# First block of a two-block transformer: the order of the adaLN weight loads, and two column tiles on scaled inputs

## The chip, the cores and the metric

One core of a Trainium2 chip runs the whole program: a first block with adaptive layer norm and 16 routed experts, then a second block of two layers. The metric is device time in microseconds (us), smaller is better. Before the change the median of three runs is 2663.65 us (2660.97 to 2667.44).

## The reference, cut to what matters

The change touches the head of the first block. Everything is float32; x and ctx are [1, 256, 1024].

```
sh1, sc1, gt1, sh2, sc2, gt2 = adaln(c, w_mod, b_mod)        # silu(c) @ w_mod + b_mod, six pieces of 1024
csh1, csc1, ...              = adaln(c_ctx, w_mod, b_mod)
hl = rmsnorm(x,   g_mix) * (1 + sc1)  + sh1
hc = rmsnorm(ctx, g_mix) * (1 + csc1) + csh1
w_q, w_kv, w_gm = split_in_proj(w_in)                        # w_in is [1024, 1792]
q, k, v, gated = hl @ w_q, hl @ w_kv (and hc @ w_kv), gelu(hl @ w_gm)
```

After this come attention over the keys of x and ctx, a spatial gating unit, an output projection, a router, and the experts, whose weights (16 experts of 24 MB) are the bulk of what is loaded.

Because the shift is the same for all tokens, hl @ W is (rmsnorm(x) g_mix (1 + sc1)) @ W plus the one row sh1 @ W.

## The kernel before, in words

Weights come through `ring`, 12 slots of 1 MiB in SBUF. SP issues all weight loads in the order of the program; a load into a slot that has been used waits until the semaphore `unit_done` counts the use of the slot's last unit. Units 0 to 7 are the first 2048 columns of `w_mod` in four chunks of 512 columns, two units each: chunks 0 and 1 are the shift sh1, chunks 2 and 3 the scale sc1. Units 8 to 14 are the seven blocks of 256 columns of `w_in`, and units 15 to 30 the rest of `w_mod`.

TensorE (PE) goes through a list written out by hand:

- `mod_part(m)` (L966): eight matmuls of one chunk of `w_mod`, 32 columns of output in each of four groups of partitions. The scalar engine (ACT) copies the bank out (`part_copy`, L2015), and `mod_sum(m)` (L980) sums the four groups into columns.
- `norm(0)` (L1008): transposes the normalised x into `ZT`, 1024 features on partitions, 256 tokens. `norm(1)` does it for ctx into `CT`.
- When all four chunks are summed, the vector engine (DVE) adds the bias (L2460) and makes `scaleA` = g (1 + sc) (L2464) and `scaleB` = shift (L2466). Then ACT and DVE turn `ZT` into hl, in place, even feature chunks on ACT (`affine`, L2026), odd ones on DVE (L2449).
- `column_tile(m)` (L1063), m = 0 to 7: `ZT` (`CT` for m = 3) times one 256-column block of `w_in`, 16 matmuls of 128 x 256: for each half t of the tokens, eight feature chunks. The tile's bank is copied to `PB` by ACT (`tile1`, L2061) or, for m = 1 and 3, by DVE (L2480).

The order on PE is: part 0, transposes of x, part 1, sum 0, norm(0), part 2, sum 1, part 3, sums 2 and 3, tiles 0 and 1, norm(1), tiles 2 to 5, further transposes, tiles 6 and 7, attention. Tile 3 needs `CT` after its own affine; on DVE the context's affine stands behind the copy of tile 1. ACT also issues the loads that are not weights: at the start a part of the constants, small vectors and x, and after `part_copy(3)` the context (1 MiB), the rest of the constants (1230 KB), three gains and `w_s` (L2042 to L2047).

The experts' first weights are loaded ahead into ring slots and other buffers as the first block releases them.

Of the kernel before, what the change touches and what calls it, by code (L numbers as in the profile page):

```python
# [176 lines left out]

def mod_unit(m):
    return U_MOD + 2 * m if m < 4 else U_MODB + 2 * (m - 4)
# [64 lines left out]
def build(nc, a, out, const, const_at):  # L244
    with ExitStack() as ctx:
# [263 lines left out]
        modL = BK[:, 0:256].rearrange("p (k m) -> p k m", k=KC)  # L509
        vgain = BK[:, 256:768]  # L510
# [146 lines left out]

        def tile_bank(m):
            return m - 12
# [47 lines left out]
        def _(sp):  # L707
# [61 lines left out]
            for ch in range(4):  # L769
                for half in range(2):  # L770
                    mod(ch, half)
            w_in = a["w_in"][0]
            for u in range(7):
                cols256(U_WIN + u, w_in, 256 * WIN_ORDER[u])
# [181 lines left out]
        def _(pe):  # L956
# [9 lines left out]
            def mod_part(m):  # L966
                bank = 4 + m % 2
                if m >= 2:
                    pe.wait_ge(part_copied, m - 1)
# [10 lines left out]
            def mod_sum(m):  # L980
                pe.wait_ge(part_copied, m + 1)
                for n in range(4):
                    last = mm(ps[:, 6, 8 * m + 2 * n:8 * m + 2 * n + 2], PART[m % 2][:, P * n:P * n + P], C("pick"),
                              start=True, stop=True)
                last.then_inc(modcols_full, 1)

            def mod_half(p, half):
                if p and not half:
                    pe.wait_ge(part_copied, 4 + p)
                    pe.wait_ge(modcols_out, 1 + p)  # L990
# [11 lines left out]
            def pair_sum(p):  # L1002
                pe.wait_ge(part_copied, 4 + p + 1)
# [52 lines left out]
            norm(0)  # L1056
            mod_part(2)
            mod_sum(1)
            mod_part(3)
            mod_sum(2)  # L1060
            mod_sum(3)
            pe.wait_ge(modcols_out, 1)
            def column_tile(m):  # L1063

                if m >= 4:
                    wait_tile(pe, m - 4, B1_TILE_BY, 0, 0)
                u = U_WIN + WIN_UNIT[m]
                wait_unit(pe, u)
                src = CT if m == 3 else ZT
                for t in range(TT):  # L1070
                    for k in range(KC):
                        if m in (0, 3) and t == 0:
                            pe.wait_ge((lhs_a, lhs_v)[k % 2], 4 * (m // 3) + k // 2 + 1)
                        last = mm(ps[:, 4 + m % 4, 256 * t:256 * t + 256], src[:, k, P * t:P * t + P],  # L1074
                                  slot(u)[:, 256 * k:256 * k + 256], start=(k == 0), stop=(k == KC - 1))
                last.then_inc(kv_full if m == 2 else unit_done, 1)

            column_tile(0)
            column_tile(1)
            norm(1)  # L1080
            for m in range(2, 6):
# [127 lines left out]
            pe.wait_ge(modcols_out, 5)  # L1209
# [777 lines left out]
        def _(act):  # L1987
# [27 lines left out]
            def part_copy(m):  # L2015
                wait_done(act, mod_unit(m) + 1)
                fn(PART[m % 2], ps[:, 4 + m % 2, :], ACT.Copy).then_inc(part_copied, 1)
# [21 lines left out]
            norm_out(0, ZT)  # L2039
            part_copy(2)  # L2040
            part_copy(3)
            act.dma_start(XC, a["ctx"][0].rearrange("(t p) d -> p t d", p=P)).then_inc(ctx_in, 16)  # L2042
# [5 lines left out]
            act.wait_ge(affine_set, 3)  # L2048
            act.wait_ge(norm_out_v, 2)
            affine(0, ZT)  # L2050
            act.wait_ge(ctx_in, 16)
            squares(1, XC)

# [359 lines left out]
        def _(dve):  # L2413
# [17 lines left out]

            def scaled(v, src):
# [22 lines left out]
            for b in (1, 3):  # L2455
# [3 lines left out]
            dve.wait_ge(modcols_full, 4)  # L2459
            tt(modc[:, 0:16, :], ps[:, 6, 0:32].rearrange("p (c w) -> p c w", w=2),  # L2460
               over(vcol[:, V1["b_mod"]:V1["b_mod"] + 16], 2), ALU.add).then_inc(modcols_out, 1)
# [1013 lines left out]
```

## Time and profile before

| | before |
|---|---|
| median of three runs | 2663.65 us |
| lowest, highest | 2660.97, 2667.44 us |
| span of the profiled execution | 2663.3 us |
| TensorE, VectorE, ScalarE busy | 87%, 48%, 17% |
| share of the span on the chain that ended last | PE 67%, DMA 30% |
| mean DMA rate | 260 GB/s |

The profiled execution has its span alone as a time of its own; that is 0.35 us below the median of the runs. PE, DVE, ACT, POOL and SP are the five engines; PEld is TensorE's weight load. The clock is the share of full speed that was granted to TensorE, 1.00 at 2.4 GHz and 0.50 at 1.2 GHz. The span's first 205 us are the first block up to the experts, the next 900 us the experts, the rest the second block.

### The profile page before, as it was taken

To read this page: it belongs to the slowest core of one execution; us is meant where nothing else is said; L and a number is where in the kernel's file an instruction comes from. 1 tells how busy PE (TensorE), PEld (TensorE's weight loads), DVE (VectorE), ACT (ScalarE), POOL (GpSimd) and SP (SyncE) were. 2 spreads that over 40 slices of the span, in tenths; PEclk is the share of its full clock that TensorE was granted. 3 is DMA by queue.
4 is the path that set the end of the run, shared out by engine and by line. 5 is a ranking of instruction groups with operands and counts; after the bars stand their busy time and mean duration, and the time that the engine had idled before them with its cause. 6 is when DMAs were issued, how large, how long until landed. Compare 5 with 4: busy or idle time off the path is not lost.

```text
span 2663.3 us, 34339 instructions
## 1 busy us (share of the span) xinstructions
PE 2307.3 (87%) x14091; PEld 1677.7 (63%) x14091; DVE 1267.3 (48%) x2371; ACT 462.5 (17%) x1070; POOL 53.4 (2%) x63
## 2 busy tenths in 40 slices
PE   7987666566666666799999999999999999999999
PEld 5662112111111221488898799888888897799888
DVE  1531111010011111466677678767667676688665
ACT  2321101010010100111022521110110124411110
POOL 0000000000000000100010000000000010000000
PEclk8988888888888888799999999999999999999999
DMA  9689999999999999964565255554544565355540
GB/s 361 224 316 412 428 429 428 427 428 428 429 429 427 428 428 429 388 204 162 160 175 191 95 150 168 158 173 163 180 164 162 157 176 174 89 179 161 164 168 16
DMA packets 251212, 694.61 MB, mean 261 GB/s; under 512 B 11104, under 2 KB 193744, under 8 KB 225616
## 3 DMA queue, kind: packets, MB, share of 16 engines
q1 hardware_dynamic: 248624, 688.54, 69.4%
q10 hardware_dynamic: 2464, 4.33, 0.4%
q8 instruction: 88, 1.44, 0.2%
q14 instruction: 36, 0.29, 0.0%
HBM read 691.79 MB, written 1.05 MB: 260 GB/s over the span
## 4 chain that ended last, share of the span: by engine, by line
PE 67%; DMA 30%; DVE 2%; ACT 1%; SPq 0%; issue 0%; POOL 0%; DVEq 0%
DMA ring<-in_w 29%; PE banks L1430 12%; PE banks L1633 10%; PE banks L1461 4%; PE banks L1465 4%; PE banks L1467 4%; PE banks L1468 4%; PE banks L1463 4%; PE banks L1457 4%; PE banks L1459 4%; PE banks L1851 3%; PE banks L1319 2%; PE banks L1074 2%; PE banks L1346 2%; PE banks L1195 1%; PE banks L1959 1%
## 5 line engine op out<-in xcount | busy, mean ns | idle before, releaser
L1319 PE MATMUL banks<-ring,BK 128*32 128x512 f32 x2000 | 308.2, 750 | 200.0 <-DMA ring<-in_w 192.2
L1319 PEld LDWEIGHTS banks<-ring,BK 128*32 128x32 f32 x2000 | 62.9, 124 | 428.8 <-DMA ring<-in_w 260.6
L1346 PE MATMUL banks<-ring,GB 128*32 128x512 f32 x976 | 128.1, 642 | 58.9 <-DMA ring<-in_w 46.3
L2692 DVE COPY QT<-banks 128x512 f32<-128x512 f32 x32 | 20.6, 686 | 283.8 <-PE banks L1319 283.8
L2807 DVE TENSOR_TENSOR ZP<-ZP,banks 128x512 f32<-128x512 f32 (+2 forms) x90 | 61.4, 683 | 154.0 <-PE banks L1465 132.3
L2723 DVE TENSOR_TENSOR ring<-ring 128x256 f32<-128x256 f32 (+2 forms) x169 | 121.8, 721 | 0.0
L2692 DVE COPY PB<-banks 128x512 f32<-128x512 f32 x32 | 20.6, 686 | 209.5 <-PE banks L1319 209.5
L2722 DVE TENSOR_TENSOR QT<-ring 128x256 f32<-128x256 f32 (+2 forms) x130 | 75.0, 577 | 63.6 <-PE banks L1430 63.6
L1346 PEld LDWEIGHTS banks<-ring,GB 128*32 128x32 f32 x976 | 25.7, 111 | 117.5 <-DMA ring<-in_w 62.4
L2184 ACT ACTIVATE ZP<-banks 128x256 f32<-128x256 f32 x90 | 34.2, 380 | 334.8 <-PE banks L1430 231.4
L1430 PE MATMUL banks<-ring,PB 128*128 128x256 f32 x352 | 90.3, 379 | 0.0
L2812 DVE TENSOR_TENSOR ZP<-ZP,banks 128x512 f32<-128x512 f32 (+2 forms) x90 | 61.3, 682 | 58.4 <-PE banks L1463 47.0
L1851 PE MATMUL banks<-ZT,ring 128*128 128x256 f32 x384 | 87.6, 381 | 0.1
L1457 PE MATMUL banks<-ring,ZT 128*128 128x256 f32 x352 | 84.7, 379 | 0.0
L1459 PE MATMUL banks<-ring,ZT 128*128 128x256 f32 x352 | 84.6, 379 | 0.0
L1851 PEld LDWEIGHTS banks<-ZT,ring 128*128 128x128 f32 x384 | 71.0, 190 | 12.3 <-issue 3.6
L2728 DVE TENSOR_TENSOR QT<-ring,QT 128x256 f32<-128x256 f32 (+2 forms) x130 | 75.4, 580 | 4.4
L1374 PE MATMUL banks<-BK,PB 128*128 128x256 f32 x256 | 64.7, 410 | 13.8 <-ACT PB L2167 13.8
L1374 PEld LDWEIGHTS banks<-BK,PB 128*128 128x128 f32 x256 | 51.4, 206 | 39.9 <-ACT PB L2167 32.5
L2803 DVE TENSOR_TENSOR ZP<-ZP,banks 128x512 f32<-128x512 f32 (+2 forms) x90 | 61.1, 679 | 31.5 <-PE banks L1467 22.8
L2726 DVE TENSOR_TENSOR QT<-ring,QT 128x256 f32<-128x256 f32 (+2 forms) x130 | 74.6, 574 | 0.0
L1457 PEld LDWEIGHTS banks<-ring,ZT 128*128 128x128 f32 x352 | 66.8, 190 | 9.3 <-ACT ZT L2233 0.2
(562 smaller groups left out, 4485.7 us busy)
## 6 DMA issues: line engine op xcount, KB each, us to landing
ring<-in_w SPq DMA_DIRECT2D x186, 2048.0 KB, 26.0
ring<-in_w_in SPq DMA_DIRECT2D x69, 1024.0 KB, 5.5
ring<-in_ffn_w_gate SPq DMA_DIRECT2D x44, 1024.0 KB, 5.5
ring<-in_ffn_w_up SPq DMA_DIRECT2D x44, 1024.0 KB, 8.0
ring<-in_ffn_w_down SPq DMA_DIRECT2D x44, 1024.0 KB, 5.2
ring<-in_w_mod SPq DMA_DIRECT2D x24, 1024.0 KB, 11.9
ring<-in_w_out SPq DMA_DIRECT2D x10, 1024.0 KB, 7.0
ring<-in_w_branch SPq DMA_DIRECT2D x8, 1024.0 KB, 6.7
```

The costliest lines, as they stand in the source:

```text
L1319: last = mm(ps[32 * j:32 * j + 32, 4 + b, :], XE[:, k, :], weights_in[:, 512 * b:512 * b + 512], start=(k < 4), stop=(k >= 4))
L1346: last = mm(ps[32 * j:32 * j + 32, 6 + half, :], HT[:, 2 * u + i, :], w[:, D * i + 512 * half:D * i + 512 * half + 512], start=(u < 2), st ...
L1374: last = mm(ps[:, c // 2, 256 * (c % 2):256 * (c % 2) + 256], YE[:, P * c:P * c + P], SELG, start=(first and c % 2 == 0), stop=last_one, s ...
L1430: return mm(product_out(at, j), lhs, rhs, start=(k == 0 and opens), stop=end, skip_group_check=True)
L1457: return mm(at, z[:, 2 * k, 0:P], one[:, even], **kw)
L1459: return mm(at, z[:, 2 * k + 1, 0:P], one[:, odd], **kw)
L1461: return mm(at, sums[:, 3], two[:, odd], **kw)
L1463: return mm(at, z[:, 2 * k + 1, P:T], wsum[:, 2, k, 0:w], **kw)
L1465: return mm(at, sums[:, 0], wsum[:, 0, k, 0:w], **kw)
L1633: last = mm(product_out(s, i)[:, P * c:P * c + P], w[:, P * c:P * c + P], z, start=(k == 0 and c == 0), stop=(k == chunks - 1), skip_group ...
L1851: last = mm(out, slot(n)[:, 256 * k + P * (c % 2):256 * k + P * (c % 2) + P], ZT[:, k, :], start=(k == 0), stop=(k == KC - 1))
L2723: tt(b12, b22, b12, ALU.subtract).then_inc(weights_summed, 1)
```

## The change

The scale chunks of `w_mod` are loaded and multiplied first (`MOD_ORDER`), then the first two blocks of `w_in`, then the shift chunks. DVE makes the scale columns as soon as the first two sums are there; ACT and DVE write a scaled copy `ZS` of the normalised x, and column tiles 0 and 1 are computed from it. Their half tiles stand between the shift's parts on PE. When the shift is there, `ZT` becomes hl as before and serves tiles 2 and 4 to 7. The shift's share of tiles 0 and 1 is added later: `shift_rows` multiplies the shift (in the first of 32 columns of `SHB`, zeros in the others) with both `w_in` blocks, 16 matmuls of 32 x 256 in bank 7; ACT copies the bank to `SHW`; `add_shift(m)` multiplies a matrix of ones with `SHW` into the tile's open bank, which adds the row to every token, two matmuls a tile. The context's load is issued earlier, the constants' and gains' after the third part's copy, and the copy of the fourth part on ACT stands behind the squares of the context.

```
+MOD_ORDER = (2, 3, 0, 1)
+SCALED = 2
 def mod_unit(m):
-    return U_MOD + 2 * m if m < 4 else U_MODB + 2 * (m - 4)
+    return U_MOD + 2 * MOD_ORDER.index(m)
...
+        ZS = ZP[:, 2048:4096].rearrange("p (c t) -> p c t", c=KC)
+        SHB = PBf[:, 4096:4352].rearrange("p (c m) -> p c m", c=KC)
+        SHW = PBf[:, 4352:4864]
...
+            w_in = a["w_in"][0]
+            for ch in MOD_ORDER[0:2]:
                 for half in range(2):
                     mod(ch, half)
-            for u in range(7):
+            for u in range(SCALED):
+                cols256(U_WIN + u, w_in, 256 * WIN_ORDER[u])
+            for ch in MOD_ORDER[2:4]:
+                for half in range(2):
+                    mod(ch, half)
+            for u in range(SCALED, 7):
                 cols256(U_WIN + u, w_in, 256 * WIN_ORDER[u])
...
+            def shift_rows():
+                pe.wait_ge(affine_set, 4)
+                for k in range(KC):
+                    for u in range(SCALED):
+                        j = k % 4
+                        last = mm(ps[32 * j:32 * j + 32, 7, 256 * u:256 * u + 256], SHB[:, k, :],
+                                  slot(U_WIN + u)[:, 256 * k:256 * k + 256], start=(k < 4 and u == 0), stop=(k >= 4),
+                                  skip_group_check=True)
+                last.then_inc(modcols_full, 1)
+            def add_shift(m):
+                pe.wait_ge(const_in, 32)
+                pe.wait_ge(part_copied, 5)
+                for t in range(TT):
+                    last = mm(ps[:, 4 + m, 256 * t:256 * t + 256], ones, SHW[:, 256 * m:256 * m + 256],
+                              start=False, stop=True, skip_group_check=True)
+                last.then_inc(unit_done, 1)
+            column_half(0, 0)
+            column_half(0, 1)
             mod_part(2)
-            mod_sum(1)
+            column_half(1, 0)
             mod_part(3)
             mod_sum(2)
+            column_half(1, 1)
             mod_sum(3)
-            column_tile(0)
-            column_tile(1)
+            column_half(2, 0)
+            shift_rows()
             norm(1)
-            for m in range(2, 6):
+            column_half(2, 1).then_inc(kv_full, 1)
+            for m in range(SCALED):
+                add_shift(m)
+            for m in range(3, 6):
                 column_tile(m)
...
             norm_out(0, ZT)
+            for c in range(0, KC, 2):
+                fn(ZS[:, c, :], ZT[:, c, :], ACT.Copy, scale=scaleA[:, 0, c:c + 1]).then_inc(lhs_a, 1)
+            act.dma_start(XC, ...)
             part_copy(2)
-            part_copy(3)
-            act.dma_start(XC, ...)
             act.dma_start(cst[:, P + 2:], const[:, P + 2:]).then_inc(const_in, 16)
...
             squares(1, XC)
+            part_copy(3)
+            act.wait_ge(affine_set, 3)
+            affine(0, ZT)
+            act.wait_ge(modcols_full, 5)
+            fn(SHW, ps[:, 7, :], ACT.Copy).then_inc(part_copied, 1)
...
+            for c in range(1, KC, 2):
+                ts(ZS[:, c, :], ZT[:, c, :], scaleA[:, 0, c:c + 1], None, ALU.mult).then_inc(lhs_v, 1)
+            first_columns(0, 4)
             copy(scaleB[:, 0:2, :], modc[:, 0:8, :].rearrange("p c w -> p w c")).then_inc(affine_set, 1)
             affine(0, ZT)
+            own.settle()
+            copy(SHB[:, :, 0], scaleB[:, 0, :]).then_inc(affine_set, 1)
             scaled(1, XC)
```

`column_half(m, t)` is the half t of `column_tile(m)`, on `ZS` where m is 0 or 1. The counts of the semaphores behind it are raised by one.

PE, before, from the last part to the first tiles (L975 `mod_part`, L983 `mod_sum`, L1074 `column_tile`, L1019 `norm`):

```order
L975 MATMUL banks<-ring,BK 32x512 [waits unit_landed6,part_copied]
L975 MATMUL banks<-ring,BK 32x512 [waits unit_landed7]
L983 MATMUL banks<-cst,GB 128x2 [waits part_copied]
L983 MATMUL banks<-cst,KCV 128x2 [waits part_copied]
L1074 MATMUL banks<-ring,ZT 128x256 [waits affine_out_scalar,unit_landed8,modcols_out]
```

PE, with the change, from the first half tile to tile 3 (L1087 the half tiles, L991 `mod_part`, L1000 `mod_sum`, L1103 `shift_rows`, L1036 `norm`, L1113 `add_shift`):

```order
L1087 MATMUL banks<-ring,ZP 128x256 x8
L991 MATMUL banks<-ring,BK 32x512 [waits unit_landed4,norm_out_vector,norm_out_scalar]
L1087 MATMUL banks<-ring,ZP 128x256 x7
L991 MATMUL banks<-ring,BK 32x512 [waits unit_landed6]
L991 MATMUL banks<-ring,BK 32x512 [waits unit_landed7]
L1087 MATMUL banks<-ring,ZP 128x256 x8
L1087 MATMUL banks<-ring,ZT 128x256 [waits affine_out_scalar,unit_landed10]
L1103 MATMUL banks<-ring,PB 32x256 x15
L1036 MATMUL banks<-cst,ZP 128x128 x15
L1087 MATMUL banks<-ring,ZT 128x256 x8
L1113 MATMUL banks<-PB,cst 128x256 [waits part_copied,constants_and_paired_rows_in]
L1087 MATMUL banks<-ring,YT 128x256 [waits affine_out_scalar,unit_landed10]
```

The half tiles of tiles 0 and 1 now stand ahead of and between the shift's two parts; the last part is followed by one half tile, and only half of tile 2 stands between the context's transposes and the two additions.

DVE, with the change, from the shift's columns to the context's affine (L2507 `affine`, L2537 the copy into `SHB`, L2548 the copies of tiles 1 and 3, L2502 the copies of `norm(1)`):

```order
L2533 COPY small<-RB 128x16 [waits modcols_out]
L2507 TENSOR_SCALAR ZT<-ZT,small 128x256 [waits affine_set]
L2537 COPY PB<-small 128x8 [waits vector_steps]
L2493 TENSOR_SCALAR ZP<-QT,small 128x1024 [waits norm_rstd]
L2548 COPY PB<-banks 128x2x256 [waits unit_done,rows_in]
L2502 COPY YT<-banks 128x512 [waits norm_turned] x2
L2507 TENSOR_SCALAR YT<-YT,small 128x256 [waits norm_out_vector,norm_out_scalar]
L2548 COPY PB<-banks 128x2x256 [waits unit_done]
```

The copy of tile 1 keeps its place ahead of the context's copies and affine, and its count is now raised by `add_shift(1)`.

## Rows read from the trace of the kernel before

**Rows 1.** The chain that ended last, 29 to 82 us and at 246: start, us, what.

```profile
29.04 1.93 PE banks L975 x8
30.97 3.52 PE banks L983 x16
34.51 0.20 DVE RB L2460
35.10 0.61 ACT ZT L2026
35.85 16.91 PE banks L1074 x64
52.76 1.75 PE banks L1019 x16
54.51 27.63 PE banks L1074 x128
...
245.65 32.46 DMA ring<-in_w
```

**Rows 2.** Windows: us, busy by engine (instructions), granted clock (PEclk), DMA share, GB/s.

```profile
26.00:28.00 2.00, 0.24 (x4) 0.00 (x0) 0.00 (x0) 0.00 (x0) 0.00 (x0) 1.00 1.02 363
...
40.00:42.00 2.00, 2.00 (x7) 1.61 (x6) 0.00 (x0) 1.48 (x4) 0.36 (x2) 0.59 0.94 380
...
105.00:110.00 5.00, 3.53 (x20) 1.97 (x24) 3.97 (x7) 0.60 (x1) 0.00 (x0) 0.66 0.01 3
...
80.00:100.00 20.00, 20.00 (x106) 16.90 (x105) 11.17 (x20) 5.48 (x11) 1.21 (x2) 1.00 0.39 125
...
140.00:160.00 20.00, 19.52 (x133) 13.49 (x132) 5.18 (x11) 4.89 (x11) 0.00 (x0) 1.00 0.77 292
...
220.00:240.00 20.00, 16.65 (x136) 7.11 (x140) 4.62 (x10) 4.32 (x6) 0.00 (x0) 1.00 1.01 430
```

**Rows 3.** Timeline of PE, 16 to 107 us (a matmul is two instructions).

```profile
16.06 1.95 PE L975 MATMUL banks<-ring,BK 128*32 128x512 f32 x16
...
20.89 1.07 PE L975 MATMUL banks<-ring,BK 128*32 128x512 f32 x8
...
23.37 1.05 PE L983 MATMUL banks<-cst,KCV 128*128 128x2 f32 x8
...
61.25 7.07 PE L1074 MATMUL banks<-ring,YT 128*128 128x256 f32 x32
...
106.47 1.92 PE L1133 MATMUL banks<-cst,ZP 128*128 128x128 f32 x8 [2.27 <-DVE ZP L2573]
```

**Rows 4.** Timeline of ACT and its queue, 31 to 40 us.

```profile
31.04 0.39 ACTq L2042 DMA_DIRECT2D QT<-in_ctx  x1
...
35.10 2.08 ACT L2026 ACTIVATE ZT<-ZT,small 128x256 f32<-128x256 f32 x4 [3.47 <-DVE small L2466]
39.29 1.06 ACT L2003 ACTIVATE ZP<-QT 128x1024 f32<-128x1024 f32 x1 [2.11 <-DMA QT<-in_ctx]
```

**Rows 5.** DMA queues from the start to 29.1 and to 34 us, then from 34 to 42: packets, MB, share.

```profile
q1 hardware_dynamic: 4939, 9.12, 86.8%
...
q1 hardware_dynamic: 6639, 10.83, 90.2%
q10 hardware_dynamic: 576, 1.16, 9.0%
...
q10 hardware_dynamic: 430, 2.34, 72.9%
q1 hardware_dynamic: 821, 0.82, 31.1%
```

**Rows 6.** The chain at 231 us, eight 32-column matmuls of 256 at full clock.

```profile
230.93 0.86 PE banks L1280 x16
```

**Rows 7.** Timeline of DVE, 52 to 57 us.

```profile
52.87 0.69 DVE L2480 COPY PB<-banks 128x512 f32<-128x512 f32 x1 [8.88 <-PE banks L1074]
53.67 0.69 DVE L2444 COPY YT<-banks 128x512 f32<-128x512 f32 x1
...
55.34 1.38 DVE L2449 TENSOR_SCALAR YT<-YT,small 128x256 f32<-128x256 f32 x4
```

More of the change, by code:

```diff
@@ L978, in mod_part, with mod_sum @@
                         last.then_inc(unit_done, 1)
[L980 to L981 removed]
+            def mod_sum(i):
+                m = MOD_ORDER[i]
+                pe.wait_ge(part_copied, i + 1)
                 for n in range(4):
[L983 removed]
+                    last = mm(ps[:, 6, 8 * m + 2 * n:8 * m + 2 * n + 2], PART[i % 2][:, P * n:P * n + P], C("pick"),
                               start=True, stop=True)
@@ L1056, in _, with column_half @@
             norm(0)
+            mod_sum(1)
+            def column_half(m, t):
+                if m >= 4 and t == 0:
+                    wait_tile(pe, m - 4, B1_TILE_BY, 0, 0)
+                u = U_WIN + WIN_UNIT[m]
+                if t == 0:
+                    wait_unit(pe, u)
+                src = CT if m == 3 else ZS if m < SCALED else ZT
+                for k in range(KC):
+                    if m in (0, 2, 3) and t == 0:
+                        pe.wait_ge((lhs_a, lhs_v)[k % 2], 4 * (0, 0, 1, 2)[m] + k // 2 + 1)
+                    last = mm(ps[:, 4 + m % 4, 256 * t:256 * t + 256], src[:, k, P * t:P * t + P],
+                              slot(u)[:, 256 * k:256 * k + 256], start=(k == 0 and (t == 0 or m >= SCALED)),
+                              stop=(k == KC - 1), skip_group_check=m < SCALED)
+                return last
@@ new lines, in column_tile @@
+            def column_tile(m):
+                column_half(m, 0)
+                column_half(m, 1).then_inc(kv_full if m == 2 else unit_done, 1)
+            def shift_rows():
+                pe.wait_ge(affine_set, 4)
+                for k in range(KC):
+                    for u in range(SCALED):
[4 more added lines that the diff above has]
+                last.then_inc(modcols_full, 1)
@@ L1059, in _ @@
             mod_part(3)
             mod_sum(2)
+            column_half(1, 1)
             mod_sum(3)
[L1062 to L1076, printed above, removed]
@@ L2013, in norm_out, with part_copy @@
                     fn(dst[:, 2 * b:2 * b + 2, :], whole(b), ACT.Copy).then_inc(norm_out_a, 1)
-            def part_copy(m):
-                wait_done(act, mod_unit(m) + 1)
-                fn(PART[m % 2], ps[:, 4 + m % 2, :], ACT.Copy).then_inc(part_copied, 1)
+            def part_copy(i):
+                wait_done(act, mod_unit(MOD_ORDER[i]) + 1)
+                fn(PART[i % 2], ps[:, mod_bank(i), :], ACT.Copy).then_inc(part_copied, 1)
             def pair_copy(p):
@@ L2430, in _ @@
             copy(modL[:, :, 16:32], over(cs[:, 8:16], 16)).then_inc(mod_lhs, 1)
+            own(nc.vector.memset(SHB, 0.0))
             def scaled(v, src):
@@ L2457, in _, with first_columns @@
             norm_out(0, ZT)
-            dve.wait_ge(modcols_full, 4)
-            tt(modc[:, 0:16, :], ps[:, 6, 0:32].rearrange("p (c w) -> p c w", w=2),
-               over(vcol[:, V1["b_mod"]:V1["b_mod"] + 16], 2), ALU.add).then_inc(modcols_out, 1)
-            dve.wait_ge(modcols_out, 1)
+            def first_columns(c, full):
+                dve.wait_ge(modcols_full, full)
+                tt(modc[:, c:c + 8, :], ps[:, 6, 2 * c:2 * c + 16].rearrange("p (c w) -> p c w", w=2),
+                   over(vcol[:, V1["b_mod"] + c:V1["b_mod"] + c + 8], 2), ALU.add).then_inc(modcols_out, 1)
+                dve.wait_ge(modcols_out, full // 2)
+            first_columns(8, 2)
             for w in range(2):
```

41 lines of the change are left out of this document (22 added, 19 removed).

## The prediction, made before the changed kernel ran

> **What bounds the kernel now.** I read the chain of waits first, then the windows, then the timelines of the three engines around the change. The chain [rows 1] shows that up to 29.04 us the program waits for the eighth unit of `w_mod`; from there PE is the chain almost without a break until tile 5 ends at 82 us, with only the bias, the columns and the first affine (34.5 to 35.85) in between. From 246 us on the chain has waits for the ring's loads. The windows [rows 2] show why a gain or loss at the head should live on all the same: at 80 to 100 us the DMA engines are 0.39 busy and at 140 to 160 us 0.77, so there the loads wait for PE to release slots, and only from 220 us (1.01, 430 GB/s) do they run without a gap. The experts' stream is a fixed number of bytes behind the PE chain; what moves tile 3 moves the end, close to one for one.
>
> So the question is when tile 3, the first piece that is alike in both kernels, starts. Before, it starts at 61.25 us [rows 3].
>
> **Part by part, on PE.** Units: a column tile is 7.07 us [rows 3], a half tile 3.5; a part is 1.95, one unit of it 1.07, a sum 1.05 [rows 3]; a norm 1.75 [rows 1].
>
> *What is removed.* Before, PE does little between 20.9 and 35.85 us: two parts and three sums, waiting for units; at 26 to 28 us it is busy for 0.24 of 2 us, then the clock falls to 0.50 and is back at full speed only within 40 to 42 us [rows 2]. That low stretch shows in the chain: tiles 0 and 1 take 16.91 us [rows 1] where two tiles at full clock take 14.1, and a part and two sums take 5.45 where they would take some 2.9. Tiles 0 and 1 now fill that time.
>
> *First tile.* norm(0) ends at 20.9 as before (the next part starts there [rows 3]), sum 1 follows to 22.0, the scale columns need about 0.6 (34.51 to 35.10 [rows 1]), the first chunk 0.6 more: the first half tile starts at 23.2. ACT's four chunks take 2.08 [rows 4], less than the eight matmuls they feed. Its `w_in` unit is the fifth load of the queue and in by then. Tile 0 ends at 30.3, part 2 at 32.2, half of tile 1 at 35.8.
>
> *Last part.* It waits for the tenth unit of the queue, where before it was the eighth. Unit 8 was seen as landed at 29.04 [rows 1], when SP's queue had moved 9.12 MB [rows 5]: 0.7 MB more than eight units of 1.05. The tenth then needs 11.2 MB on that queue, with 1.16 MB for the early loads and 1.05 MB for the context, which now goes ahead of it: 13.4 MB. By 34 us 11.99 MB had moved [rows 5]; at about 0.38 MB a us the sum is there at 37.7. The constants begin near 37 (issued after part 2's copy, about 33; the context's took 8.2 us from issue at 31.04 to its use at 39.29 [rows 4], and brought 2.34 MB with what follows it between 34 and 42 us) and take a part: I say 38.5. Bounds: 36.5 and 41.
>
> *To tile 2.* Second unit of the part to 39.6, sum 2 to 40.6, half of tile 1 to 44.2, sum 3 to 45.2, columns and affine 1.35 as before (34.49 to 35.85 [rows 1]): half of tile 2 starts at 46.5 and ends at 50.1. The squares of the context on ACT, ahead of part 3's copy, are hidden: the context is in at about 33, they take some 2 us.
>
> *Added.* `shift_rows`: 16 matmuls of 256 with 32 output columns. The trace has no row where two in sequence have the same column group, as here (k then u). Lower bound: eight such matmuls that rotate through four groups take 0.86 [rows 6], so 1.7. Upper: no overlap, 0.44 each as in a tile, 7.1. I take half the upper, 3.5, since each neighbouring pair shares a group and the pairs do not. It ends at 53.6. The Trainium skill (TensorE: Matmul & The Clock Gate, Part 3) says that outputs at different 32-partition positions run concurrently, in program order; it has no price for pairs in one group. By its full packing the term would be the lower bound.
>
> norm(1) to 55.3 (ctx is scaled by 49), the other half of tile 2 to 58.9. `add_shift` is 4 matmuls of 256, 1.8 at a tile's rate; `SHW` (one ACT copy, 0.6) was ready before. It ends at 60.6.
>
> *A new wait.* Before, tile 1 is copied at 52.87, the context's copies follow at 53.67 and its affine at 55.34 [rows 7], all under tile 2. Now the copy of tile 1 on DVE waits for `add_shift(1)`, and the context's copies and affine are queued behind it; PE's next work is tile 3, which needs them. From 52.87 to the affine's start are 2.47 us, 0.25 of them waits for the transposes, and ACT's first chunk is 0.6 [rows 1]: PE stands for 2.9 us. Tile 3 starts at 63.5: **2.3 us later** than before.
>
> *Clock.* A wait of 2.27 us on PE at 104 us [rows 3] was followed by a low stretch: 0.66 over 105 to 110 us [rows 2], so 0.34 times 5, or 1.7 us of work, is lost. The new waits are about 1.8, 1.3 and 2.9 us; before, one such low stretch lies in the same time and is already in the 61.25. I add 1.0 for one new one at better than even odds. Both ends: 0 and 3.4.
>
> *Costs nothing.* The memset of `SHB` lies on DVE while it waits for the root of x's squares. `unit_done` for units 8 and 9 now comes at 59.7 and 60.6 rather than 44 and 52.8, so SP's loads of units 20 and 21 are released later. The twenty units before them and ACT's 4.3 MB are 25 MB, which at 0.36 to 0.39 MB a us keep the engines busy to beyond 65 us. If this cover were gone, these units have until attention, behind the row at 106 us [rows 3]. Tiles 4 to 7 and their copies keep their order.
>
> Sum: +2.3 and +1.0 is **+3.3 us** on the profiled span of 2663.3; the median of the runs stands 0.35 above it. I forecast 2666.8.
>
> **Rivals.**
>
> 1. *The constants starve SP's queue: slower.* Between 34 and 42 us, with the context and the constants on ACT's queue, SP's queue moved 0.82 MB in 8 us, a tenth of a MB a us, against 0.36 before [rows 5]. If the constants start while the tenth unit's last packets are under way, it lands at 41 rather than 38.5; and the eleventh (tile 2's) needs another 1.05 MB, which with 3.7 us of constants and then gains at half the rate is in at 45 to 49, where PE wants it at 46.5. That is 2.5 to 5 more: +6 to +8, 2671. It decides if the tenth unit is later than 39. For: the measured ratio. Against: before the tenth come 2 KB rows, which held more of the bandwidth than the 1 KB ones of `w_in`. The Trainium skill (DMA: Bandwidth & Descriptors, Queues, rings and completion order) says that each DMA engine takes turns between queues packet by packet; taken strictly, 1 KB against packets of 4 KB and more is the fifth or less that the row shows, and it speaks against a change that brings ACT's loads ahead of needed weights. The trace agrees: 821 packets took 0.82 MB, 430 took 2.34.
>
> 2. *All new costs at their low ends: slightly faster.* Shift rows 1.7, the tenth unit at 37, no low clock: tile 3 at 60.2, 1.0 earlier: 2662.6.
>
> 3. *The head does not count.* If the loads from 110 us on were already the limit, 2 or 3 us at the head would be lost in the ring: no change, 2663.6. Against it: the share of 0.77 at 140 to 160 us [rows 2].
>
> 4. *Faster beyond noise.* Only if tile 3 starts before 56 us. The extra PE work (5.3) and the wait (2.9) would have to vanish while the idle and low-clock time of before (5 to 8 us) is recovered whole. I see no mechanism for it.
>
> **How the numbers follow.** Forecast case 0.47, rival 1 0.25, rival 2 0.13, rival 3 0.09, rival 4 0.06. What can be told from no change here is about 0.2%, 5.3 us: below 2658.3 or above 2669.0. The forecast case (2663 to 2670) gives same 0.41, slower 0.06; rival 1 same 0.06, slower 0.19; rivals 2 and 3 same 0.20, faster 0.02; rival 4 faster 0.06. That is faster 0.08, same 0.67, slower 0.25. The range reaches from the low end of rival 2 with the runs' own spread, 2659.5, to rival 1's time and a little more, 2673.
>
> **What would show it.** In the changed profile: the first half tile near 23 us at full clock; a wait of PE for a unit of `w_mod` that ends near 38.5 (a later end is rival 1); `shift_rows` between 1.7 and 7 us long; PE idle some 2.9 us ahead of tile 3, released by ACT or DVE from `YT`; tile 3 at 63 to 65 us; and the first wait of the chain for the experts' loads, at 245.65 before [rows 1], later by the same amount. I am wrong if tile 3 starts before 61, or if it moves and the end does not.

## The result, and the profile after

| | before | with the change |
|---|---|---|
| median of 21 runs | 2663.72 us | 2668.82 us |
| lowest, highest | 2660.07, 2667.69 us | 2663.53, 2677.25 us |
| ratio | | 1.0018, 95% interval 1.0012 to 1.0024 |
| span of the profiled execution | 2663.3 us | 2663.2 us |

The change makes the kernel 5.1 us slower at the median. It also widens the times: 7.6 us from lowest to highest before, 13.7 after. A time is not a span: wherever the record has both for one execution, the time is 1.7 to 1.9 us longer. The profiled execution of the changed kernel took 2665.04 us with a span of 2663.2, one of the short ones. The span of 2663.3 in the first profile of before therefore stands for a time of about 2665.1 us (an estimate from that difference), 1.4 above the median and not 0.35 below it. So this pair compares a short execution of the changed kernel with a longer than usual one of the old kernel, and shows no loss. It took more profiles to find the loss. Here is the first one.

The chain of waits after, 20 to 60 us (start, us, what); it answers to [rows 1]:

```profile
19.88 18.69 DMA ring<-in_w_mod
...
38.61 1.06 PE banks L991 x8
39.67 0.98 PE banks L1000 x8
40.66 3.56 PE banks L1087 x16
44.22 0.80 PE banks L1000 x8
45.04 0.19 DVE RB L2519
...
45.46 0.61 ACT ZT L2076
...
46.20 3.69 PE banks L1087 x16
49.90 1.90 PE banks L1103 x32
51.80 1.90 PE banks L1036 x16
53.69 3.46 PE banks L1087 x16
57.15 1.74 PE banks L1113 x8
```

The head now waits for `w_mod` until 38.61 us instead of 29.04, and from there the path is the one the prediction wrote down: last part, sum, half of tile 1, sum, columns and affine, half of tile 2, `shift_rows` (L1103), norm(1) (L1036), the other half, `add_shift` (L1113). The timeline of PE shows what stands before and behind; it answers to [rows 3]:

```profile
22.95 7.14 PE L1087 MATMUL banks<-ring,ZP 128*128 128x256 f32 x32 [1.10 <-ACT ZP L2094]
...
38.61 1.06 PE L991 MATMUL banks<-ring,BK 128*32 128x512 f32 x8 [1.12 <-DMA ring<-in_w_mod]
...
46.20 3.69 PE L1087 MATMUL banks<-ring,ZT 128*128 128x256 f32 x16 [1.20 <-ACT ZT L2076]
49.83 1.97 PE L1103 MATMUL banks<-ring,PB 128*32 128x256 f32 x32
...
61.70 8.83 PE L1087 MATMUL banks<-ring,YT 128*128 128x256 f32 x32 [2.83 <-ACT YT L2076]
```

Tile 0 starts at 22.95 us at full clock (in the kernel before at 35.85, with the clock at 0.50), so the computation of tiles 0 and 1 did move into the wait for `w_mod`. But tile 3 starts at 61.70, 0.45 later than before, and takes 8.83 us instead of 7.07: the clock went low behind the wait of 2.83 us. DVE and ACT show where that wait is from; the rows answer to [rows 7] and [rows 4]:

```profile
58.98 0.69 DVE L2548 COPY PB<-banks 128x512 f32<-128x512 f32 x1 [10.74 <-PE banks L1113]
59.59 1.28 DVE L2502 COPY YT<-banks 128x512 f32<-128x512 f32 x2
60.98 1.38 DVE L2507 TENSOR_SCALAR YT<-YT,small 128x256 f32<-128x256 f32 x4
```

```profile
22.31 0.46 ACTq L2095 DMA_DIRECT2D QT<-in_ctx  x1
...
32.92 0.35 ACTq L2097 DMA_DIRECT2D cst<-in_constants  x1
...
39.74 0.60 ACT L2067 ACTIVATE KCV<-banks 128x512 f32<-128x512 f32 x1 [2.24 <-PE banks L991]
```

DVE stood for 10.74 us until `add_shift(1)` had finished tile 1; only then came the context's copies, ready since 53.7 us. The windows, against [rows 2]: the DMA engines again have room at 80 to 160 us and none at 220 to 240.

```profile
60.00:65.00 5.00, 3.29 (x9) 2.70 (x10) 2.25 (x6) 2.55 (x5) 0.00 (x0) 0.73 1.05 387
...
80.00:100.00 20.00, 20.00 (x107) 17.81 (x106) 12.71 (x21) 4.10 (x9) 1.50 (x3) 1.00 0.44 144
140.00:160.00 20.00, 19.40 (x132) 12.76 (x133) 6.36 (x12) 5.79 (x13) 0.00 (x0) 1.00 0.78 297
...
220.00:240.00 20.00, 16.03 (x138) 6.19 (x131) 4.74 (x9) 4.85 (x6) 0.00 (x0) 1.00 1.01 429
```

The prediction also named the chain's first wait for the experts' loads as a sign. It begins at 248.62 us, against 245.65 before: 3.0 later, so the delay of the head is still there at 249 us. The two spans end alike all the same; the rest of the program differs by about 3 us between these two executions, and no run shows where. In the other two profiles of the change that wait begins at 253.54 and 257.20 us, in the second profile of before at 245.10.

Three theories were tested. A: whatever delays tile 3 delays the end, and the wait ahead of tile 3 is the change's main loss. B: the constants' load meets the needed units of `w_mod` and makes the head vary. C: short waits of PE at the head bring the low clock, by an amount that is drawn anew in each run, in both kernels.

### The profile page after: what moved, and what is told of

Same layout as the page of the kernel before. It is cut to its first block, busy times and chain, and to the rows that moved or that the text cites. A ratio compares the mean times of both kernels' runs of the same rounds, so it can differ in the third digit from the quotient of the medians.

```text
span 2663.2 us, 34433 instructions
## 1 busy us (share of the span) xinstructions
PE 2304.0 (87%) x14131; PEld 1675.3 (63%) x14131; DVE 1267.9 (48%) x2378; ACT 463.3 (17%) x1075; POOL 53.4 (2%) x63
## 3 DMA queue, kind: packets, MB, share of 16 engines
HBM read 691.79 MB, written 1.05 MB: 260 GB/s over the span
## 4 chain that ended last, share of the span: by engine, by line
PE 66%; DMA 30%; DVE 2%; SPq 1%; ACT 1%; issue 0%; POOL 0%; DVEq 0%; ACTq 0%
DMA ring<-in_w 29%; PE banks L1480 12%; PE banks L1683 10%; PE banks L1515 4%; PE banks L1517 4%; PE banks L1513 4%; PE banks L1518 4%; PE banks L1511 4%; PE banks L1507 4%; PE banks L1509 4%; PE banks L1901 3%; PE banks L1369 2%; PE banks L1087 2%; PE banks L1396 2%; PE banks L1245 1%; PE banks L2009 1%
## 5 line engine op out<-in xcount | busy, mean ns | idle before, releaser
L1424 PE MATMUL banks<-BK,PB 128*128 128x256 f32 x256 | 66.7, 419 | 13.7 <-ACT PB L2223 13.7
```

What stands on the lines that cost most here:

```text
L1424: last = mm(ps[:, c // 2, 256 * (c % 2):256 * (c % 2) + 256], YE[:, P * c:P * c + P], SELG, start=(first and c % 2 == 0), stop=last_one, s ...
```

## Experiments

All but one were timed in turn with the kernel before, in three groups, each on a chip of its own. The first group has the second set of the change, the context first, the constants late and the known delay. The second has the two together, the filler ahead of tile 3 and the kernel before with fillers. The third has the third set of the change and the other fillers. The kernel before had medians of 2662.57, 2662.68 and 2662.44 us there (32, 29 and 27 runs). A ratio is always to the kernel before on the same chip, with its 95% interval.

### The kernels as they are: how much one profile says

The changed kernel was profiled and timed twice more, and the kernel before was profiled once more.

> The changed kernel once more, for a second profile and a second set of times. Theory A (the head's delay arrives at the end): tile 3 starts 0.5 us and ends 2.2 us later than before, as in the first profile, and the median is 2.2 to 5 us above the kernel before. Theory B (the head varies from run to run, because the constants' load meets the needed weights): the wait for the last unit of w_mod or for tile 2's unit of w_in is longer in this profile than the 1.12 and 0 us of the first, and tile 3 starts at 64 us or later.

Measured: median 2668.03 us (2661.78 to 2676.89), ratio 1.0021 (1.0009 to 1.0034). Its profile is as theory B had it: the last unit of `w_mod` landed at 39.31 us behind a wait of 2.06 us (1.12 in the first profile), and tile 3 started at 65.71, not at 61.7. Tile 2's unit of `w_in` was not late.

> The changed kernel a third time, beside its variants on one chip. Theory C (low clock drawn anew): tile 3 ends between 70 and 75 us, always behind a wait of 2.83 us and always at the low clock at first, and the median is 4 to 6 us above before. If tile 3 runs at full clock in this profile, the claim that the wait always brings the low clock falls.

Measured: median 2668.88 us (2665.14 to 2677.06), ratio 1.0026 (1.0014 to 1.0037). This profile caught one of the long executions: 2677.06 us. Tile 3 ended at 78.2 us, later than the 70 to 75 that were expected, and the median is 6.4 above before, not 4 to 6.

> The kernel before once more, for a second profile. Theory C (how long the clock stays low at the head is drawn anew in each run, in both kernels): tile 3 starts at 57.5 to 61.5 us, not at 61.25 again, with the last unit of w_mod landing within 27.5 to 29.5 and the low stretch of another length than the 13.7 us of the first profile. If the head is the same each time: 61.25 within 0.5.

Measured: 2661.20 us. The timeline of PE in this second profile of before:

```profile
27.89 1.89 PE L975 MATMUL banks<-ring,BK 128*32 128x512 f32 x8 [1.57 <-DMA ring<-in_w_mod]
...
34.65 15.82 PE L1074 MATMUL banks<-ring,ZT 128*128 128x256 f32 x64 [1.37 <-ACT ZT L2026]
...
58.96 7.07 PE L1074 MATMUL banks<-ring,YT 128*128 128x256 f32 x32
```

The last unit landed 1.2 us earlier than in the first profile, tiles 0 and 1 took 15.82 us instead of 16.91, and tile 3 started at 58.96, not 61.25. Of the two profiles of before, the first has the slower head. The long execution of the changed kernel, on PE:

```profile
40.12 1.94 PE L991 MATMUL banks<-ring,BK 128*32 128x512 f32 x8 [2.93 <-DMA ring<-in_w_mod]
41.99 1.87 PE L1000 MATMUL banks<-cst,GB 128*128 128x2 f32 x8
43.72 6.68 PE L1087 MATMUL banks<-ring,ZP 128*128 128x256 f32 x16
...
52.38 5.38 PE L1087 MATMUL banks<-ring,ZT 128*128 128x256 f32 x16 [1.20 <-ACT ZT L2076]
...
69.58 8.83 PE L1087 MATMUL banks<-ring,YT 128*128 128x256 f32 x32 [2.83 <-ACT YT L2076]
```

Compare line by line with the first profile above. The unit landed at 40.12 instead of 38.61, 1.5 us later. The wait of 2.93 us (1.12 there) was followed by a low clock: the unit took 1.94 us for 1.06, the sum 1.87 for 1.05, the half tile 6.68 for 3.70. A second low stretch fell on the half of tile 2 (5.38 for 3.69) and a third on tile 3. A unit 1.5 us late has become 7.9 us at tile 3 (69.58 against 61.70): 1.5 from the landing, 6.4 from what ran at the low clock. The windows of the same profile show the clock (the column after the engines):

```profile
40.00:42.00 2.00, 1.88 (x9) 0.22 (x9) 0.00 (x0) 0.00 (x0) 0.00 (x0) 0.50 1.10 348
42.00:45.00 3.00, 3.00 (x15) 2.82 (x12) 0.00 (x0) 0.60 (x1) 0.00 (x0) 0.50 1.10 328
45.00:50.00 5.00, 5.00 (x13) 3.94 (x13) 0.00 (x0) 0.00 (x0) 0.00 (x0) 0.52 1.11 340
50.00:55.00 5.00, 3.80 (x18) 3.25 (x17) 3.13 (x9) 2.07 (x4) 0.00 (x0) 0.82 1.10 348
```

In the second profile of the change, with the unit at 39.31, one low stretch followed ahead of tile 3 (3.3 us lost), and again one on tile 3.

### A known delay at the same place, in the kernel before

```
             column_tile(1)
+            for _ in range(5):
+                mm(ps[:, 7, 0:T], ident, ZT[:, 0, :], start=True, stop=True)
             norm(1)
```

> The kernel before with five more matmuls of 256 columns (2.2 us on PE) between tile 1 and the context's transposes. Theory A: tile 3 starts and ends 2.2 us later and the program takes 2 to 3 us more. If a delay at the head is swallowed by the loads: 0 to 1 us. If the end answers with more than the delay (the same delay as the change makes): 4 to 6 us.

Measured: median 2664.83 us, 2.3 above before, ratio 1.0010 (1.0001 to 1.0019). A delay of 2.2 us between tile 1 and tile 3 arrives at the end as a delay, and the best estimate is its own size. The interval, 0.3 to 5.1 us, excludes that it is swallowed whole; it is too wide to exclude that the end answers with half of it or with twice.

### The wait ahead of tile 3, taken away

In the changed kernel, the context's copies and affine go ahead of the copies of the tiles, on both engines:

```
-            tile1(0, ACT.Copy)
             norm_out(1, CT)
             act.wait_ge(norm_out_a, 4)
             act.wait_ge(norm_out_v, 4)
             affine(1, CT)
+            tile1(0, ACT.Copy)
...
+            norm_out(1, CT)
+            dve.wait_ge(norm_out_a, 4)
+            dve.wait_ge(norm_out_v, 4)
+            affine(1, CT)
             for m in (1, 3):
-                if m == 3:
-                    norm_out(1, CT)
-                    dve.wait_ge(norm_out_a, 4)
-                    dve.wait_ge(norm_out_v, 4)
-                    affine(1, CT)
```

> The context's copies and its affine stand ahead of the copies of tiles 0 and 1 on ACT and DVE. Theory A: PE's wait of 2.83 us ahead of tile 3 goes, tile 3 starts at 58.9 us and at full clock, ends at 66.0 where the change has 70.4, and the program is 4 to 5 us faster than the change: 1 to 3 us faster than before. Theory B: the same gain in this profile, but the times stay spread over some 13 us and the median stays above 2664.

Measured: median 2662.26 us (2661.00 to 2666.86), ratio 1.0001 (0.9993 to 1.0010) to before and 5.8 below the change on the same chip. On PE:

```profile
38.60 1.06 PE L991 MATMUL banks<-ring,BK 128*32 128x512 f32 x8 [1.13 <-DMA ring<-in_w_mod]
...
56.98 1.89 PE L1113 MATMUL banks<-PB,cst 128*128 128x256 f32 x8
58.70 7.07 PE L1087 MATMUL banks<-ring,YT 128*128 128x256 f32 x32
65.61 13.98 PE L1087 MATMUL banks<-ring,ZT 128*128 128x256 f32 x64
```

Tile 3 follows `add_shift` without a gap and runs at full clock; up to there the head is the first profile's to 0.02 us. Tile 4 starts at 65.61 instead of 70.37: 4.8 us, 3.0 of them at the start of tile 3 (2.83 of it the wait) and 1.76 in its length. The expected start and clock came true; the gain of 1 to 3 us over the kernel before did not. Without that one wait the change neither costs nor gains anything that the interval (1.9 us below to 2.7 above) can tell. The spread shrank as well, though the constants were as early as before, which theory B had not expected. One caution: this profile's span, 2663.4 us, is no shorter than that of the first profile of the change, although tile 4 starts 4.8 us earlier. The chain's first wait for the experts' loads, at 245.91 against 248.62 us, is 2.7 earlier; the difference is lost behind it. It is the medians that show the gain.

### The constants' load, moved behind the last part

All five loads of the constants, the gains and `w_s` are moved:

```
             part_copy(2)
-            act.dma_start(cst[:, P + 2:], const[:, P + 2:]).then_inc(const_in, 16)
...
-            act.dma_start(wsR, a["w_s"][0].rearrange("g i j -> i g j")).then_inc(kept_in, 16)
             act.wait_ge(ctx_in, 16)
             squares(1, XC)
             part_copy(3)
+            act.dma_start(cst[:, P + 2:], const[:, P + 2:]).then_inc(const_in, 16)
...
+            act.dma_start(wsR, a["w_s"][0].rearrange("g i j -> i g j")).then_inc(kept_in, 16)
```

> The loads of the constants, gains and w_s are issued behind the copy of the last part (near 40 us) instead of near 33. Theory A: the last unit of w_mod lands up to 1 us earlier, nothing else moves, 0 to 1 us faster than the change. Theory B: the spread of the times narrows to that of the kernel before (some 8 us) and the median falls by 3 us or more.

Measured: median 2666.14 us (2664.02 to 2669.52), ratio 1.0015 (1.0006 to 1.0024): 1.9 below the change, which the overlapping intervals do not set apart from nothing, with a spread of 5.5 us instead of 15.1. The last unit of `w_mod`, on PE's timeline:

```profile
37.44 1.07 PE L991 MATMUL banks<-ring,BK 128*32 128x512 f32 x8 [0.54 <-DMA ring<-in_w_mod]
```

It landed at 37.44 us, against 38.61, 39.31 and 40.12 in the three profiles of the change. The DMA queues from 36 to 40 us (packets, MB, share) say why. The long execution of the changed kernel:

```profile
q10 hardware_dynamic: 165, 1.30, 79.8%
q1 hardware_dynamic: 298, 0.31, 23.1%
```

and with the constants late:

```profile
q1 hardware_dynamic: 1375, 1.40, 110.3%
```

By 36 us SP's queue had moved 10.6 MB in all four profiles, a little more than ten units. What was missing were a few last packets of the tenth unit, and these shared their engines with the constants: 0.31 MB on SP's queue in 4 us instead of 1.40. The packets of `w_mod` are of 2 KB, those of `w_in` behind them of 1 KB and most of the constants' about 10 KB, so the trace tells them apart. With the constants late, the last of 2 KB were moved before 37 us. In the first profile one came between 37 and 37.5 and one by 38; in the long execution about one came in each half microsecond from 36.5 to 39.5. The unit was used some 0.6 to 1.1 us after the last of them in each. The Trainium skill (DMA: Bandwidth & Descriptors, Queues, rings and completion order) says that an engine takes turns between its queues by packets. The trace agrees: from 37.44 to 40.12 us the two queues of the long execution moved 138 and 133 packets, but 0.14 MB for SP and 0.86 MB for ACT; in the other two profiles of the change it is 110 to 101 and 134 to 130 packets. Against the one profile with the constants late, this costs 1.2 to 2.7 us of landing time on one unit.

How much it costs goes with when the constants are issued, which is when ACT has copied the third part. Issued at 32.92 us (first profile, and 32.90 with the context first) the unit landed at 38.6; at 32.68, at 39.31; at 32.62, at 40.12. In the profile with the filler ahead of tile 3 (below), tile 0 ran slowly, the constants were issued at 33.64, SP's queue moved 0.70 MB between 36 and 40 us, and PE did not wait for the unit: it was there by 38.1. In these five profiles an earlier issue of the constants goes with a later last unit, and about one microsecond in the issue decides between no wait on their account and 2.7 us.

The profile of this kernel does not show the gain at tile 3: a low stretch fell on the half of tile 2 (5.38 us for 3.69), tile 3 again took 8.83 us behind its wait, and tile 4 started at 70.89, later than in the first profile of the change.

### Both together

> The context's copies ahead of the tiles' copies and the constants' loads late, together. Theory A: the two gains add: 5.5 us from the first (measured against the change), 1.5 to 2 from the second: median 1 to 2 us below the kernel before. If the order of loads gains only through the wait ahead of tile 3: no better than the first alone, as the kernel before within 0.5 us.

Measured: median 2662.20 us (2659.93 to 2666.34), ratio 1.0001 (0.9992 to 1.0009). The median is 0.5 us below before and 0.06 below the context's step alone; that the gains add does not show, though the interval would still allow 2 us. In this profile a low stretch lay on the half of tile 2 (5.38 us for 3.69), and tile 3 started at 59.68, later than with the context's step alone. The earlier landing was there (the sum behind the unit started 0.7 us earlier); the clock took 1.7 us.

### Idle matmuls in the waits of PE

`filler(n)` issues n matmuls of the identity with itself (128 columns) into bank 7, where nothing is kept at that time. Its results are not used. In the changed kernel, ahead of tile 3:

```
             for m in range(SCALED):
                 add_shift(m)
+            filler(12)
```

> The changed kernel with 12 idle matmuls of 128 columns (2.6 us, results unused) in PE's wait ahead of tile 3. Theory C (the low clock behind the wait costs 1.8 us, the wait itself 2.8): tile 3 starts when it did (2.83 us behind add_shift, 0 to 0.3 more) but takes 7.07 us instead of 8.83, and the median falls by 1.8 us against the change. If the length of tile 3 is not the clock's doing: it stays at 8.8 us and the time does not fall.

Measured: median 2667.71 us (2661.92 to 2676.76), ratio 1.0018 (1.0009 to 1.0028): 5.0 us above before on its chip, where the three sets of the change are 5.1, 5.5 and 6.4 above, in a spread of 15 us. In the profile tile 3 took 7.14 us, but a low stretch lay on tile 0 (8.83 us for 7.14), behind the wait of 1.10 us ahead of it. On the times this is inconclusive.

Fillers in the early waits alone, then with the 12 as well:

```
+                    if i == 3 and k == 4:
+                        filler(6)
...
             mod_sum(3)
+            filler(4)
             column_half(2, 0)
```

> The changed kernel with six idle matmuls of 128 columns ahead of the last unit of w_mod and four behind the last sum, none ahead of tile 3. Theory C: no low stretch before 60 us, tile 3 starts at 61.5 to 62.5 and still takes 8.8 us; the long times (above 2672 us, 8 of 42 so far) go, and the median falls by 1 to 2 us. If the long times have another cause: they stay.

> The same with the 12 matmuls ahead of tile 3 as well. Theory C: tile 3 starts at 61.5 to 62.5 and ends 7 us later, near 69; the median is 2.5 to 4 us below the change and 1 to 2.5 above before. If the clock is not what the change loses: within 1 us of the change.

Measured: early ones alone 2666.86 us (2665.61 to 2669.93), ratio 1.0018 (1.0008 to 1.0028); all 2665.81 us (2664.53 to 2669.70), ratio 1.0016 (1.0007 to 1.0025), beside 2668.88 for the change (7 runs); the intervals overlap with the change's 1.0014 to 1.0037. The long times are gone in both: none of 20 runs is above 2670, where 10 of the change's 37 are above 2672. With the early ones alone, PE at tile 0 and at tile 3:

```profile
22.96 8.83 PE L1093 MATMUL banks<-ring,ZP 128*128 128x256 f32 x32 [1.10 <-ACT ZP L2101]
...
62.85 7.14 PE L1093 MATMUL banks<-ring,YT 128*128 128x256 f32 x32 [2.83 <-ACT YT L2083]
```

Here the wait of 2.83 us was not followed by a low clock, which I had said it always would be. It was in all three profiles of the change and with the constants late, and not here. The other half of the expectation, no low stretch before 60 us, failed: in both profiles tile 0, which has no filler ahead of it, took 8.83 us at the low clock. This slow tile 0 again put the constants' issue late, at 33.72 and 33.74 us, and SP's queue had moved 11.17 and 11.15 MB by 37.44 (10.80 to 10.88 in the three profiles of the change). So in these two profiles the last unit was not held up, and they do not show what the fillers do when it is. The six ahead of the unit themselves hold PE until 39.75, later than the unit's landing in the first profile of the change (38.61). That the fillers removed the long times rests on the 20 times alone; the constants moved late removed them as well (11 runs, none above 2669.6), without a filler.

The kernel before, with fillers in its own waits at 24 to 36 us:

```
+                    if m == 3 and k == 4:
+                        filler(10)
                     if k % 4 == 0:
                         wait_unit(pe, n)
...
             mod_sum(1)
+            filler(2)
             mod_part(3)
             mod_sum(2)
             mod_sum(3)
+            filler(5)
```

> The kernel before with 17 idle matmuls of 128 columns (3.7 us) in PE's waits between 24 and 36 us. Theory C: the clock stays at full speed through the head, tiles 0 and 1 take 14.1 us instead of 16.9 (15.8 in another profile), tile 3 starts near 57 us, and the median is 1 to 3 us below the kernel before, without any of the change. If the fillers delay the parts by as much as the clock gives back: within 1 us of before.

Measured: median 2659.15 us (2657.52 to 2663.89), ratio 0.9986 (0.9978 to 0.9995). On PE:

```profile
26.25 2.50 PE L968 MATMUL banks<-cst 128*128 128x128 f32 x20
28.67 1.06 PE L981 MATMUL banks<-ring,BK 128*32 128x512 f32 x8
29.67 1.05 PE L989 MATMUL banks<-cst,GB 128*128 128x2 f32 x8
...
33.50 14.05 PE L1082 MATMUL banks<-ring,ZT 128*128 128x256 f32 x64 [0.66 <-ACT ZT L2034]
...
56.04 7.07 PE L1082 MATMUL banks<-ring,YT 128*128 128x256 f32 x32
```

Two tiles in 14.05 us, tile 3 at 56.04, and the granted clock is 1.00 in every stretch from 10 to 80 us. Seventeen idle matmuls give 3.5 us, more than the 1 to 3 that were expected and more than any form of the change. The profile is of the shortest of the eleven executions (2657.52 us), so it shows the head at its best. This is the fastest kernel of the study, ahead of both.

The same fillers, on the changed kernel with the context first and the constants late:

> Context first and constants late, with the six and four fillers. Theory C: tile 3 starts at 58 to 58.7 us and full clock, ends near 65.3; the median is 2660 to 2661.5, below before by 1 to 2.5 us, but not below the kernel before with fillers (tile 3 ended at 63.1 there, 2659.15), since the change adds 3.9 us of matmuls. If it is faster than 2659 the order of the change is worth more than its matmuls cost once its waits are gone.

Measured: median 2662.61 us (2660.64 to 2666.08), ratio 1.0002 (0.9993 to 1.0011). Tile 3 started at 58.91 at full clock and nothing in the head was low any more, yet the time is that of before and not the 2660 to 2661.5 that were expected. Between this and the kernel before with fillers, 58.91 against 56.04 at tile 3, there is no low clock to blame. What is left is the change's own matmuls (3.9 us), its later last unit, short waits of 1.10, 0.39 and 0.20 us, and the six fillers themselves: they hold PE until 38.80, where with the constants late alone the unit was used at 37.44. These shares were not separated.

### All fourteen profiles side by side

The start of tile 4 (when tile 3 is done) and the span of the same execution, us:

| kernel | tile 4 | span |
|---|---|---|
| before with fillers | 62.95 | 2655.7 |
| change, context first | 65.61 | 2663.4 |
| change, context first, constants late, fillers | 65.81 | 2660.7 |
| before, second profile | 65.87 | 2659.4 |
| change, context first, constants late | 66.59 | 2660.4 |
| before + 2.2 us | 66.78 | 2662.4 |
| change, filler ahead of tile 3 | 68.09 | 2662.2 |
| before, first profile | 68.16 | 2663.3 |
| change, early fillers | 69.84 | 2665.1 |
| change, all fillers | 69.86 | 2662.7 |
| change, first profile | 70.37 | 2663.2 |
| change, constants late | 70.89 | 2667.4 |
| change, second profile | 74.38 | 2668.0 |
| change, third profile | 78.24 | 2675.3 |

The line through them has a slope of 1.10 and a correlation of 0.94; the spans scatter by 1.5 us about it, and by 3.4 at most (the context first). Without the longest execution it is 0.97 and 0.88. A microsecond at tile 3 is thus worth about one at the end, 2600 us later; the changes of the medians, +2.3, -5.8 and -3.5 us for the known delay, the wait taken away and the fillers, say the same without the profiles' choice of executions.

## Why the prediction was right, and where it was not

The forecast was 2666.8 us, 3.15 above the median then shown, mostly as no change; measured were 2668.82 and a ratio of 1.0018, inside the range and just inside the 0.2%. That it is inside the 0.2% is luck: the two later sets of the change gave 1.0021 and 1.0026. So is part of the nearness, as two terms were off in opposite directions. The sum has two slips: 2663.3, 3.3 and 0.35 make 2666.95, and the 0.35 compares a span with times (above).

**What bounds the kernel.** Right. The DMA shares at 80 to 160 us said that a delay at the head lives on; the delay of known size (+2.3 for 2.2 us, interval 0.3 to 5.1), the two other steps of known place and the slope near 1 show it. Rival 3, that the head does not count, falls.

**First tile, removed wait.** Right: forecast 23.2, found 22.95.

**The last part's unit.** Forecast 38.5 with bounds 36.5 and 41; found 38.61, 39.31 and 40.12. In the first profile the sum of 13.4 MB was there at 37.44 us (forecast 37.7), and with the constants late the unit landed at 37.44, with 13.3 MB moved. With them early it landed later, when SP's queue had moved 10.9 MB and not the 11.2 of the forecast. Their share in the landing is real, 1.2 to 2.7 us against that one profile.

**shift_rows.** Mis-sized: I took 3.5 us, half of no overlap, since pairs share a column group; it took 1.97 in every profile, close to the lower bound of 1.7. The lower bound was the better price: 0.12 us a matmul against 0.11 in [rows 6], so the pairs on one column group cost next to nothing more. The Trainium skill (TensorE: Matmul & The Clock Gate, Part 3) has matmuls with outputs at different 32-partition positions run at the same time, and the trace agrees: 16 of them took 1.97 us, where one after the other they would have taken 7.1. (The two of a pair also share their weights; no run separates that.)

**add_shift and the new wait.** Right: 1.8 and 2.9 forecast, 1.89 and 2.83 found, from the queue on DVE. It was named as the wait that takes the place of the one removed, and taking it away, with the low clock behind it, removed the whole loss (5.8 us).

**Clock.** The term that was too small. I added 1.0 us for one new low stretch. Found were 1.76 on tile 3 in each of the three profiles of the change and, in two of them, one or two stretches more (3.3 us and 6.4, the excess of the unit, the sum and the half tiles over the first profile). The step that failed is "before, one such low stretch lies in the same time and is already in the 61.25": it is, but as a slow draw. The first profile of before had tile 3 at 61.25, the second at 58.96, and the one with 2.2 us added at 59.87, so 57.7 without them. Of the 2.3 us between the first two, 1.15 are the last unit's landing (29.04 against 27.89) and 1.1 the low clock on tiles 0 and 1 (16.91 against 15.82). I set a likely course of the changed kernel against a slow course of the old one. By these two profiles the base was 2.3 to 3.6 us too late. Together with the clock it outweighs the 1.5 us that `shift_rows` was too dear, and the loss came out 2 us larger than forecast. The terms are from three profiles and not from the median execution, so they give the direction of the miss and not its exact split.

**The signs.** First half tile, landing, `shift_rows`, the wait ahead of tile 3 and its releaser came as written, and the wait for the experts' loads came later. Tile 3 was named for 63 to 65 us and came at 61.70, 65.71 and 69.58: in none of the three was it inside.

**Rival 1** had the right first half: the constants hold up the tenth unit, and if it is late, the time is near 2671. That happened in a part of the runs. Its second half, that tile 2's unit of `w_in` is late, happened in none: the half of tile 2 waited for ACT's affine, 1.20 us, in all of them. Its threshold of 39 us fits the three profiles, but most of the price came from the clock: of 7.9 us in the long execution 1.5 were the landing. One reading in it is off: in [rows 5] SP's queue has a quarter of the bytes (0.82 of 3.16 MB) and twice ACT's packets, not a fifth or less; the even turns show only where both queues have work throughout, as from 37.44 to 40.12 us above. **Rival 2** was half right (cheap shift rows) and did not decide. **Rival 4** did not occur.

**Open.** Why the long times are absent with the context first (11 runs, none above 2667) although the constants were early there. The last unit can be late in that kernel too. Eleven runs may have missed it, or the long times need the wait ahead of tile 3 as well. No run tells these apart. Which of PE's waits brings a low clock in a given execution stays open as well: the same 2.83 us did in four profiles and did not in one, and the wait of 1.10 us ahead of tile 0, which all the profiles of the changed kernels have, did in three of ten.

## What to carry to other kernels

Filling a wait with work from behind it can win no more than what the wait and the low clock cost; here that did not cover 3.9 us of added matmuls and a new wait of 2.8, and the new wait came from the order of copies on another engine, not from PE's list. Look for what is queued behind the instruction that now waits. When the difference is a few us in a part that is sensitive to the clock, compare several profiles of each kernel at one landmark near the change, since a single one of before can be off by as much as the effect.

## What was not expected of the hardware

- A unit landing 1.5 us later moved tile 3 by 7.9 us, through low stretches of the clock behind waits of 1.2 and 2.9 us. Idle matmuls in such waits gave 3.5 us on the kernel before. With them the changed one had no long times in 20 runs, for a reason that its two profiles do not show.
- Sixteen matmuls of 256 with 32 output columns, two in sequence on the same column group, took 1.97 us, 0.12 each, as against 0.11 each in [rows 6], where the groups rotate.
- By 36 us SP's queue had moved the bytes of ten units in all four profiles. The tenth was seen as landed 1.4 us after that with nothing on ACT's queue, and 2.6 to 4.1 us after it with the constants on it. The earlier the constants were issued, between 32.6 and 33.6 us, the later the unit landed.
